# One raw-weight slot exchanged for a fourth buffer of upper parts, with three reorders

**Profile.** How to read it: one execution, slowest core, us unless ns; L and a number is a source line. 1 busy time by engine, 2 the same in 40 slices (tenths; PEclk the granted TensorE clock), 3 DMA queues, 4 the chain that set the end, 5 groups by cost and what they waited for, 6 DMA issues and landing times.

```text
span 1423.0 us, 18669 instructions
## 1 busy us (share of the span) xinstructions
PE 1388.8 (98%) x7233; PEld 1179.0 (83%) x7233; DVE 1149.8 (81%) x1448; ACT 888.6 (62%) x1099; POOL 52.7 (4%) x89
## 2 busy tenths in 40 slices
PE   8999999999999999999999999999999999999996
PEld 7998888887899877788888888888888888888875
DVE  6666756656776678798999998999999989989886
ACT  6344444434544444577777777777777777777763
POOL 2200300400000000010000000000000000000000
PEclk9999999999999999999999999999999999999998
DMA  9844795554543324699999999999999999999931
GB/s 353 263 159 156 232 318 178 179 196 158 178 147 103 107 76 155 241 342 404 377 355 371 357 349 384 356 360 367 365 358 370 357 375 354 357 370 359 365 132 45
DMA packets 142425, 392.20 MB, mean 276 GB/s; under 512 B 13216, under 2 KB 40288, under 8 KB 142080
## 3 DMA queue, kind: packets, MB, share of 16 engines
q1 hardware_dynamic: 138096, 377.01, 73.5%
q0 software_dynamic: 3504, 12.13, 2.6%
q10 hardware_dynamic: 736, 1.84, 0.4%
HBM read 383.60 MB, written 7.34 MB: 275 GB/s over the span
## 4 chain that ended last, share of the span: by engine, by line
PE 86%; DVE 10%; ACT 2%; issue 1%; DMA 0%; DVEq 0%; ACTq 0%
PE bank L1674 26%; PE bank L1675 26%; PE bank L1676 26%; DVE weights_lo L1053 4%; PE bank L2219 1%; PE bank L1994 1%; PE bank L2074 1%; ACT weights_hi L685 1%; PE bank L1981 1%; PE bank L1855 1%; PE bank L1984 1%; PE bank L2178 0%; PE bank L2179 0%; DVE hT_lo L1114 0%; PE bank L2245 0%
## 5 line engine op out<-in xcount | busy, mean ns | idle before, releaser
L1053 DVE TENSOR_TENSOR weights_lo<-raw_weights,weights_hi 128x1024 fp32r<-128x1024 f32 x708 | 827.9, 1224 | 89.6 <-ACT weights_hi L685 86.9
L685 ACT CAST weights_hi<-raw_weights 128x1024 fp32r<-128x1024 f32 x708 | 705.6, 1054 | 190.2 <-PE bank L1676 182.0
L1674 PE MATMUL bank<-weights_hi,gathered_hi 128*128 128x512 f32 (+1 forms) x784 | 290.1, 370 | 0.4 <-DVE weights_lo L1053 0.4
L1675 PE MATMUL bank<-weights_hi,gathered_lo 128*128 128x512 f32 (+1 forms) x784 | 288.9, 369 | 0.0
L1676 PE MATMUL bank<-weights_lo,gathered_hi 128*128 128x512 f32 (+1 forms) x784 | 288.4, 368 | 0.0
L1674 PEld LDWEIGHTS bank<-weights_hi,gathered_hi 128*128 128x128 f32 x784 | 147.6, 188 | 26.3 <-DVE weights_lo L1053 1.0
L1676 PEld LDWEIGHTS bank<-weights_lo,gathered_hi 128*128 128x128 f32 x784 | 147.4, 188 | 25.2
L1675 PEld LDWEIGHTS bank<-weights_hi,gathered_lo 128*128 128x128 f32 x784 | 147.6, 188 | 24.9
L1674 PE MATMUL bank<-weights_hi,expert_hiddenT_hi 128*128 128x512 f32 x352 | 141.1, 401 | 0.0
L1676 PE MATMUL bank<-weights_lo,expert_hiddenT_hi 128*128 128x512 f32 x352 | 139.1, 395 | 0.0
L1675 PE MATMUL bank<-weights_hi,expert_hiddenT_lo 128*128 128x512 f32 x352 | 139.1, 395 | 0.0
(11 more groups left out here) (316 smaller groups left out, 1578.5 us busy)
## 6 DMA issues: line engine op xcount, KB each, us to landing
raw_weights<-in_fe_w_down SPq DMA_DIRECT2D x176, 512.0 KB, 5.0
raw_weights<-in_fe_w_gate SPq DMA_DIRECT2D x128, 512.0 KB, 5.0
raw_weights<-in_fe_w_up SPq DMA_DIRECT2D x128, 512.0 KB, 4.8
raw_weights<-in_fe_w_gate SPq DMA_DIRECT2D x48, 384.0 KB, 4.0
raw_weights<-in_fe_w_up SPq DMA_DIRECT2D x48, 384.0 KB, 4.0
raw_weights<-in_ga_w_in SPq DMA_DIRECT2D x32, 512.0 KB, 10.6
raw_weights<-in_mb_w_in SPq DMA_DIRECT2D x32, 512.0 KB, 4.3
raw_weights<-in_fd_w_gate SPq DMA_DIRECT2D x22, 512.0 KB, 4.0
```

Source lines behind the costliest of these rows:

```text
L685: a.copy(whi[:, u % HIS, half], raw[:, slot_of(u), half]).then_inc(hi_ready, 1)
L1053: d.tensor_tensor(wlo[:, slot_of(u), half], raw[:, slot_of(u), half], whi[:, u % HIS, half].bitcast(F32), ALU.subtract).then_inc(lo_ready, 1)
L1674: m.matmul(o, sh, mh, start=start, stop=False, **kw)
L1675: m.matmul(o, sl, mh, start=False, stop=False, **kw)
```

**Old kernel.**

| what | before |
|---|---|
| median of three runs | 1427.65 us |
| profiled execution: time, span | 1424.72 us, 1423.0 us |
| busy in the span: TensorE, VectorE, ScalarE | 1388.8, 1149.8, 888.6 us |
| TensorE busy in 700 to 900 us (experts) | 200.00 of 200.00 us |
| transfers in 700 to 900 us | share 0.99, 363 GB/s |
| share of the chain by TensorE, VectorE, ScalarE | 86%, 10%, 2% |
| expert loads of 512 KB, issue to landing (median) | 4.8 to 5.0 us |

**Task.**

```python
def swiglu(h, w_gate, w_up, w_down):
    return (jax.nn.silu(h @ w_gate) * (h @ w_up)) @ w_down

for i in range(2):
    h = rms_norm(x, norm_mix[i])
    x = x + (gmlp_mixer if i == 0 else mlstm_mixer)(h, ...)
    h = rms_norm(x, norm_ffn[i])
    x = x + (swiglu if i == 0 else moe_swiglu)(h, ...)
    g = sigmoid(rms_norm(x, norm_ple[i]) @ ple_w_gate[i])
    x = x + g * (p[i] @ ple_w_proj[i])
return rms_norm(x, norm_final)

def gmlp_mixer(h, ...):
    u, v = split(gelu(h @ w_in), 2)      # v first in the kernel
    mixed = spatial_mix(layer_norm(v))
    return (u * mixed) @ w_out

def mlstm_mixer(h, ...):
    xm, z = split(h @ w_in, 2)
    ...                                  # conv, q, k, v, gates, 8 heads
    return (sigmoid(z) * (hn + skip * xc)) @ w_out
```

**Modification.** The ring has ten slots instead of eleven, so six instead of seven before the experts, and there are four buffers of upper parts instead of three; together they take the same memory. ScalarE rounds the third unit of u ahead of the first Gelu of u instead of behind it. In the FFN, ScalarE and VectorE round the last unit ahead of the copies of the last hidden block instead of behind them. In the mLSTM, TensorE does one group of z instead of two ahead of the transposes of `a_tok`, and three instead of two behind them.

```diff
--- before.py
+++ after.py
@@ -112,10 +112,10 @@
     units += [("out", (A["ple_w_gate"][1],), i, 0) for i in range(KD // 2)]
 
 
-    SLOTS = 11
+    SLOTS = 10
     LENT = 4
     EARLY = SLOTS - LENT
-    HIS = 3
+    HIS = 4
 
     HALVES = (slice(0, 1024), slice(1024, 2048))
 
@@ -746,7 +746,7 @@
                 split_hi(U_GIN + 2 * i + 5)
             for i in range(4):
                 un = U_GIN + 8 + 2 * i + 2
-                split_hi(un + 2)
+                split_hi(un + (3 if i == 0 else 2))
                 for b in range(2):
                     act.wait_ge(u_scaled, 2 * i + b + 1)
                     uu = uT[:, 4 * i + 2 * b:4 * i + 2 * b + 2, :]
@@ -786,6 +786,8 @@
                         for t in range(NT):
                             a.activation(sg[:, t, :], ps[gu_bank(b) + t][:, 0:FB], ACT.Silu, scale=rstd[:, t:t + 1]).then_inc(silu_done, 1)
                         split_hi(un + 2)
+                    if b == NB:
+                        split_hi(base_unit + down_pos[b - 2] + 2)
                     if 1 <= b <= NB:
                         act.wait_ge(hid_turned, b)
                         a.copy(hidTh[:, (b - 1) % 2].rearrange("p j t -> p (j t)"), ps[2][:]).then_inc(hidT_hi, 1)
@@ -1264,6 +1266,8 @@
                         d.scalar_tensor_tensor(out=hid[:, b % 2, t, :], in0=ps[gu_bank(b) + t][:, FB:2 * FB], scalar=rstd[:, t:t + 1],
                                                in1=sg[:, t, :], op0=ALU.mult, op1=ALU.mult).then_inc(hid_ready, 1)
                     split_lo(un + 2)
+                if b == NB:
+                    split_lo(U_FFN + down_pos[b - 2] + 2)
                 if 1 <= b <= NB:
                     dve.wait_ge(hidT_hi, b)
                     d.tensor_tensor(hidTl[:, (b - 1) % 2].rearrange("p j t -> p (j t)"), ps[2][:],
@@ -2033,12 +2037,12 @@
                 m.matmul(ps[7][:, 64:64 + H], tri_incl[:], logf[:, 0, :], start=True, stop=True)
                 m.matmul(ps[7][:, 64 + H:64 + 2 * H], ones[:], logf[:, 0, :], start=True, stop=False)
                 m.matmul(ps[7][:, 64 + H:64 + 2 * H], tri_incl[:], logf[:, 1, :], start=False, stop=True).then_inc(cums_mm, 1)
-                z_block(1, 1, range(0, 2))
+                z_block(1, 1, range(0, 1))
                 pe.wait_ge(a_ready, 1)
                 for t in range(NT):
                     ins = m.transpose(ps[7][0:H, 256 + t * P:256 + (t + 1) * P], a_tok[:, t, :], ident[:])
                 ins.then_inc(a_turned, 1)
-                z_block(1, 1, range(2, 4))
+                z_block(1, 1, range(1, 4))
                 pe.wait_ge(m_ready, 1)
                 for t in range(NT):
                     ins = m.transpose(ps[7][:, 96 + t * H:96 + (t + 1) * H], scan[0][:, P + t * P:P + (t + 1) * P], ident[0:H, 0:H])
```

**Predicted.** TensorE was taken to set the pace nearly everywhere, busy for 1388.8 of 1423.0 us. Removing waits of 1.40 + 1.30 + 1.22 = 3.9 us, with no prefetch loss, gave 1423.8 us, range 1421.0 to 1427.0.

**After the run.** New time over old: 0.9967, so close to no change.

The changed kernel takes 1422.21 us, the median of nine runs (1419.20 to 1426.33); the kernel before takes 1427.65 us beside it. The ratio is 0.9967, with a 95% interval of 0.9955 to 0.9979. The profiled execution took 1419.2 us with a span of 1417.5 us, where before it was 1424.72 us and 1423.0 us. TensorE is busy for the same 1388.8 us.

A forecast was written before the change was run, and what follows sets the result against it.

The forecast's parts named there:

- TensorE's gaps are what can be won: Whole kernel: TensorE is busy 1388.8 of 1423.0 us and no matmul goes, so only its standing time can be won.
- All three waits that were named: TensorE's waits at 81.02 (u, 1.40 us), 338.81 (last FFN unit, 1.30 us) and 481.38 (mLSTM scan, 1.22 us) would go.
- The sum of the three waits, 3.9 us: Gated MLP, FFN and mLSTM: 1.40 + 1.30 + 1.22 = 3.9 us won, all on the path to the end.
- the fourth buffer lets the first two waits go: At u and the last FFN unit: a fourth buffer spares rounding the wait for earlier units, winning 1.40 and 1.30 us.
- The third reorder: mLSTM: one z group ahead of the transposes starts the scan about 1.4 us sooner, ending TensorE's 1.22 us wait.
- the slot given up costs nothing: Expert stage: a load has six units, 16.3 us, instead of eight and lands in about 5.0 us; no loss expected.
- The prediction's rival: Expert stage: transfers busy 0.99 need eleven slots; 1% is 7.5 us, time 1431 us; slower by over 0.2%: chance 0.08.
- the room before the experts is similar: Before the experts: six slots at over 5 us a unit leave room similar to the expert stage, so no loss.
- the waits at the end of the heads stay: End of the heads: the waits there remain, being set by VectorE's order; no gain counted.

**Why the prediction held, and the step that failed.**

Each unit of weights lands in a slot of a ring; ScalarE rounds it into one of a few buffers (the upper part), VectorE makes the lower part from the two, and TensorE multiplies by both. A landmark is a place in TensorE's program whose time is read in every trace: the first spatial mix of the gated MLP, the first transpose for the FFN, the first block projection of the mLSTM, and the scan. The main cause of the gain is the order of this and the other work in the engines' programs. With the three reorders alone, the ring and the buffers as before, the kernel took 0.9972 of the time before (0.9958 to 0.9986), and at the scan of the mLSTM TensorE was 4.5 us ahead. With the slot exchanged for the buffer alone it took 0.9995 (0.9986 to 1.0004) and was 0.9 us ahead. The whole change was 5.2 us ahead there; the two parts add up to 5.4. These leads were won at full clock, and the gain is not the clock's: over its nine runs the changed kernel had a mean granted clock of 0.993, over 18 runs the kernel before had 0.994.

- **TensorE's gaps are what can be won: right.** The change takes no matmul away, TensorE is busy for 1388.8 us before and after, and the median fell by 5.4 us, from 1427.65 to 1422.21, to a ratio of 0.9967 (0.9955 to 0.9979). All three waits that were named (1.40, 1.30 and 1.22 us) are gone.
- **The sum of the three waits, 3.9 us: right for the reorders, a little small.** With the reorders alone the three places gave 1.7, 1.5 and 1.3 us, read from one landmark to the next, 4.5 us in all. Each place gave 0.1 to 0.3 us more than the wait that the timeline shows ahead of the matmul; why stays open. The median came out 1.6 us under the forecast of 1423.8; these 0.6 us and the 0.9 us of the buffer, below, make up 1.5 of them at the landmarks.
- **That the fourth buffer lets the first two waits go: wrong.** The prediction gave the fourth buffer as what lets ScalarE round a unit of u ahead of the Gelu, and the last FFN unit ahead of the copies of the last hidden block. With three buffers and the reorders ScalarE rounded the one at 68.27 us and then stood idle for 7.26 us ahead of the Gelu, and rounded the other at 329.71 us with 1.37 us to spare; both waits were gone. With four buffers and the old order both waits stood, at 1.41 and 1.30 us. What made these roundings late was the instruction ahead of them in ScalarE's program: the Gelu, which waited for VectorE's scaling of u, and the copy of the hidden block, which had waited 3.26 us for TensorE's transposes. That the time was hit all the same is luck in this step: the change brought the order and the buffer together, so it did not matter to the sum which of them was needed.
- **A gain that the sum lacked: 0.9 us by the buffer.** At the end of the gated MLP ScalarE waited 1.07 us for a free buffer; the lower weights, the gated lower part and TensorE (0.64 us) were late behind it on VectorE. With four buffers the rounding comes without a wait, and TensorE's wait is gone. The sum left this out, though TensorE's wait of 0.64 us stood in the trace of the kernel before, under the name of the gated part and not of the weights. The times do not show this gain clear of noise; the landmarks do.
- **The third reorder: right.** In the mLSTM, one z group instead of two ahead of the transposes that the scan waits for cut the scan's wait for TensorE from 2.81 to 1.37 us, and TensorE's own wait for the scan from 1.22 us to none. This needs neither buffer nor slot.
- **That the slot given up costs nothing: right.** With ten slots and three buffers beside the reorders TensorE came to each landmark within 0.1 us of the kernel with eleven slots, in one run. The expert stage took 729.5 us before, after, and with nine slots. The prediction's rival, that transfers busy for 0.99 of that stage need the depth of the ring, falls with that.
- **That the room before the experts is similar: only partly right.** With nine slots, so five before the experts, ScalarE waited 3.2 us in the FFN for one load and TensorE's lead behind the FFN was 2.9 us instead of 3.8, in one run. Ten slots leave little more than is needed there.
- **That the waits at the end of the heads stay: right.** TensorE waited 3.4 us for ScalarE there before and 3.3 us after. That VectorE's order sets them was not tried.

The Trainium skill, "TensorE: Matmul & The Clock Gate", section "Architectural detail: the array is 16× 32×32, not 1× 128×128", says of the queues of VectorE and ScalarE that they are strictly first in, first out. The trace agrees: with the old order and four buffers ScalarE stood idle for 15.78 us ahead of the Gelu, though the rounding behind it had a free buffer: moved ahead of the Gelu, with the same four buffers, it started at 63.14 us, 14.7 us before the Gelu.

**What to carry to other kernels.**

Here a buffer more helped only where the instruction waited for the buffer; where it stood behind another instruction that waited, moving it was the whole gain and cost no memory. To tell the two apart, look at what the late engine was doing just ahead of the late instruction: a wait of its own, or a wait of its neighbour. A transfer share of 0.99 with a load queue that waits only for TensorE did not mean that the ring was short: take a slot away and look at the length of the stage.

**What had not been expected of the hardware.**

One program's runs differ by more than this change is worth, and they go with the granted clock: the changed kernel took 1419.20 us at a mean granted clock of 0.996 and 1426.33 us at 0.989. The profiles show where. TensorE's granted clock falls to half (0.50 of full speed, 1.2 instead of 2.4 GHz) for a few us in stretches where it has just stood still or made only small matmuls, and not in the same places in every run. With the reorders alone it fell at the end of the heads, after TensorE had waited 1.82 us, and at the start of the experts, amid 32 router matmuls of 128x8 with TensorE busy throughout; in the kernel after it fell behind the experts, at a wait of 2.22 us. Windows of the kernel before, then of the kernel after, then with the reorders alone, and last one more of the kernel after (window, length, busy time and count of PE, PEld, DVE, ACT, POOL, then the granted clock, DMA share, GB/s):

```profile
515.00:540.00 25.00, 19.31 (x129) 17.04 (x127) 19.77 (x59) 15.66 (x37) 1.36 (x2) 1.00 0.28 88
590.00:600.00 10.00, 8.93 (x64) 7.92 (x63) 9.20 (x36) 5.88 (x8) 0.00 (x0) 0.99 0.53 211
600.00:610.00 10.00, 10.00 (x55) 8.61 (x54) 5.96 (x8) 7.58 (x12) 0.00 (x0) 0.84 0.32 107
```

```profile
515.00:540.00 25.00, 19.24 (x115) 16.57 (x115) 20.23 (x46) 15.25 (x35) 1.36 (x2) 1.00 0.31 111
590.00:600.00 10.00, 8.93 (x60) 7.63 (x58) 7.56 (x25) 7.68 (x11) 0.00 (x0) 1.00 0.25 84
600.00:610.00 10.00, 9.71 (x44) 8.05 (x44) 9.53 (x10) 8.18 (x9) 0.00 (x0) 1.00 0.63 221
```

```profile
515.00:540.00 25.00, 20.62 (x109) 17.23 (x109) 18.82 (x48) 14.31 (x33) 1.36 (x2) 0.86 0.33 116
590.00:600.00 10.00, 10.00 (x38) 8.82 (x38) 7.90 (x34) 5.90 (x7) 0.00 (x0) 0.52 0.21 84
600.00:610.00 10.00, 10.00 (x60) 8.66 (x59) 5.51 (x6) 6.72 (x11) 0.00 (x0) 0.97 0.42 118
```

```profile
1370.00:1380.00 10.00, 7.78 (x27) 5.43 (x25) 7.37 (x9) 2.60 (x4) 0.00 (x0) 0.83 0.01 2
```

In 590 to 600 us TensorE was busy for 8.93 us in both of the first two kernels, and only the first went on to a lower clock (0.84 of full speed, against 1.00). From the scan to the first transpose of the experts it took 158.5 us before, 157.1 us after, and 161.8 us with the reorders alone, though the reorders touch nothing there. From the last transpose of the hidden features to the end it took 53.6 us before and 54.7 after, and between 1370 and 1400 us the clock fell only in the kernel after; so the lead of the two profiles is 5.2 us at the scan, 6.6 at the experts and 5.5 at the end. A span of one profile (1422.7 us with the reorders alone) can hide a gain of 4.5 us, and landmarks ahead of such a stretch show it. The Trainium skill, "TensorE: Matmul & The Clock Gate", section "Part 1: The HAM clock gate", describes a gate that halves TensorE's clock when it has not been busy. The two levels of this case, 1.00 and 0.50, agree with that. Whether the new order changes how often the clock falls stays open: mean clocks of 0.993 with it and 0.994 before are too close to tell.
